# Adding the ALiBi term of the near-diagonal score tiles with identity products on TensorE instead of a pass on VectorE

## The chip, the cores and the metric

The kernel runs on the 8 cores of one Trainium2 chip, all with the same program. Four batch entries of 4096 tokens are split in two halves each: core 2b takes the first half of entry b, core 2b+1 the second half (fed to it in reversed token order). Each core computes 2048 tokens of output and needs the keys and values of all 4096. The metric is device time in microseconds of the slowest core. The cores don't exchange data.

## The reference, cut to what matters

One layer: a norm and a projection, a differential attention with an ALiBi bias, a short convolution beside it, an output projection, a gated addition and a final norm. What the change touches is the bias on the scores:

```python
def alibi_slopes(n_heads):
    h = jnp.arange(1, n_heads + 1, dtype=jnp.float32)
    return jnp.exp2(-8.0 * h / n_heads)            # 1/4, 1/16, 1/64, 1/256

def one_block(args):                               # q1, q2, k1, k2: (B,4,4096,64); v: (B,4,4096,128)
    ...
    dist = jnp.abs(qpos[:, None] - kpos[None, :]).astype(jnp.float32)
    bias = -slopes[:, None, None] * dist[None]
    s1 = jnp.einsum('bhqd,bhkd->bhqk', q1_blk, k1).astype(jnp.float32) * scale + bias
    s2 = jnp.einsum('bhqd,bhkd->bhqk', q2_blk, k2).astype(jnp.float32) * scale + bias
    probs = jax.nn.softmax(s1, axis=-1) - lam * jax.nn.softmax(s2, axis=-1)
    return jnp.einsum('bhqk,bhkv->bhqv', probs.astype(v.dtype), v)
```

## The kernel before, in words

The program has three stages: norms and projections (to about 384 us of the trace), attention (384 to 910 us), and the output projection with the gate and the last norm. Every engine has its instructions in one fixed order, that of the Python code, and waits are semaphore counts written out by hand (`need` waits for the token that `mark` gave).

**Attention.** A unit is one head h (0 to 3) with one chunk qc (0 to 3) of 512 queries; there are 16 units, head by head. A tile is one block of 128 keys against the unit's 512 queries. The keys of a unit fall in up to three groups, taken in this order: A (blocks ahead of the queries), B (blocks behind them), C (the 4 blocks that overlap the chunk). Blocks so far off that their weight is nil are left out: head 0 has 4 tiles each in A and B, head 1 up to 14, heads 2 and 3 have all. There are 396 tiles in all, and 64 of them are of group C. In A and B the bias is a number for each key (a column of `biasA` or `biasB`), and a factor for each query (`fAB`) is put on the group's sum afterwards. In group C the sign of q - k changes within a block, so the bias is a whole matrix, a shifted 128x512 piece of `T_unit` (|q - k|) times -slope.

**The loop.** Iteration i calls `emit_S(i)` and then `emit_PV(i - 2)`:

- S (L648, L650): two matmuls, one for each half of the differential pair, each on 64 of TensorE's rows, into one of two buffers `psS` of 128x1024. They wait until the buffer of tile i - 2 has been read.
- Groups A and B: ScalarE takes the exponential straight from `psS` (L672) into one of three buffers `ET`.
- Group C: VectorE first computes `T_unit * (-slope) + psS` (L658) into a buffer `DG` in SBUF, which frees `psS`; ScalarE takes the exponential from `DG` (L664).
- PV (L732): eight matmuls of 128x129, into three accumulators `psA`; the first tile of a group waits until VectorE has taken the last group out of `psA`.

**At the end of a group** VectorE empties `psA`: three copies into `STG` (L757) after A and B, followed three iterations later by eight scaling operations (L777 or L781, function `scaled_acc`); three additions into `OACC` (L743) after C. Then `finalize_part1` normalises the unit on VectorE (L678 to L695) and GpSimd (L698 to L703), and its part 2, taken up at the end of the seventh iteration, has four transposes on TensorE (L711) and one operation on VectorE (L715).

What sets the order on VectorE around a group C: L658 of a tile is queued when its S is issued, and that is two iterations ahead of the PV of the same iteration number; so L658 of the first two C tiles stands ahead of the copies L757 that empty the B group.

**At the start** GpSimd fills `T_unit` (L217), ScalarE takes its absolute value (L224) and computes `fAB` (L226); then the norms begin: ScalarE squares a tile of x (L308), VectorE and GpSimd make the scale (L312, L315), VectorE scales (L323). There are three buffers for x; the load of the fourth waits for the first L323.

Of the kernel before, what the change touches and what calls it, by code (L numbers as in the profile page):

```python
# [6 lines left out]
F32 = mybir.dt.float32  # L7
BF16 = mybir.dt.bfloat16
AF = mybir.ActivationFunctionType
ALU = mybir.AluOpType  # L10
# [6 lines left out]
NH = 4  # L17
EPS = 1e-6
SLOPES = [2.0 ** (-8.0 * (h + 1) / NH) for h in range(NH)]
# [59 lines left out]
def build_program(debug=None):  # L79
# [25 lines left out]
    with es:  # L105
        PE = Eng(nc, es, "pe", nc.tensor)
        ACT = Eng(nc, es, "act", nc.scalar)
        DVE = Eng(nc, es, "dve", nc.vector)
# [4 lines left out]
        def sb(name, shape, dt):  # L113
            return es.enter_context(nc.sbuf_tensor(name, shape, dt))
# [9 lines left out]
        QT = QTF[:].rearrange("p (h s) -> p h s", h=NH)  # L124
# [23 lines left out]
        uhalo = sb("uhalo", [128, 4], F32)  # L148

        T_unit = sb("T_unit", [128, 896], F32)  # L150
        iotaA = sb("iotaA", [128, 13], F32)
        iotaB = sb("iotaB", [128, 32], F32)
        iotaF = sb("iotaF", [128, 8], F32)
# [70 lines left out]
        ACT.mark(ACT.eng.activation(out=T_unit[:], in_=T_unit[:], func=AF.Abs))  # L224
        for h in range(NH):
            ACT.mark(ACT.eng.activation(out=fAB[:, h, :], in_=iotaF[:], func=AF.Exp, scale=-SLOPES[h]))  # L226

        cv = Carver()
        HT = cv.take([128, 8, SO], BF16)
# [346 lines left out]
        cv = Carver()  # L576
        MIXA = cv.take([128, NH, SO], BF16)
        ET = [cv.take([128, 1024], BF16) for _ in range(3)]
        DG = [cv.take([128, 1024], F32) for _ in range(2)]
        OACC = [cv.take([128, 8, 129], F32) for _ in range(2)]  # L580
        OT = [cv.take([128, 4, 128], F32) for _ in range(2)]
        ON = [cv.take([128, 4, 128], F32) for _ in range(2)]
# [18 lines left out]
        with pes:  # L601
# [41 lines left out]
            def emit_S(i):  # L643
                t = tiles[i]
                h, qc, kt = t["h"], t["qc"], t["kt"]
                b = i % 2
                PE.need(psS_free[b])
                PE.eng.matmul(psS[b][:, 0:512], lhsT=KT[0:64, h, kt * 128:(kt + 1) * 128], rhs=QT[0:64, h, qc * 512:(qc + 1) * 512],  # L648
                              start=True, stop=True)
                tk_s = PE.mark(PE.eng.matmul(psS[b][:, 512:1024], lhsT=KT[64:128, h, kt * 128:(kt + 1) * 128],  # L650
                                             rhs=QT[64:128, h, qc * 512:(qc + 1) * 512], start=True, stop=True))
                e = i % 3
                if t["g"] == "C":
                    g_ = dgi[0] % 2
                    dgi[0] += 1
                    off = 384 - 128 * (kt - 4 * qc)
                    DVE.need(tk_s, dg_free[g_])
                    tk_d = DVE.mark(DVE.eng.scalar_tensor_tensor(  # L658
                        out=DG[g_][:].rearrange("p (j q) -> p j q", j=2),
                        in0=T_unit[:, off:off + 512].unsqueeze(1).to_broadcast([128, 2, 512]), scalar=-SLOPES[h],  # L660
                        in1=psS[b][:].rearrange("p (j q) -> p j q", j=2), op0=ALU.mult, op1=ALU.add))
                    psS_free[b] = tk_d
                    ACT.need(tk_d, et_free[e])
                    tk_E[i] = ACT.mark(ACT.eng.activation(out=ET[e][:], in_=DG[g_][:], func=AF.Exp, bias=negM[:], scale=1.0))  # L664
                    dg_free[g_] = tk_E[i]
                else:
                    if t["g"] == "A":
                        bias = biasA[:, h, 4 * qc - kt:4 * qc - kt + 1]
                    else:
                        bias = biasB[:, h, kt - 4 * qc:kt - 4 * qc + 1]  # L670
                    ACT.need(tk_s, et_free[e])
                    tk_E[i] = ACT.mark(ACT.eng.activation(out=ET[e][:], in_=psS[b][:], func=AF.Exp, bias=bias, scale=1.0))  # L672
                    psS_free[b] = tk_E[i]

            def finalize_part1(unit, h, qc, tks):
                u = unit % 2
# [425 lines left out]
```

How the kernel before makes its waits and increments, by code:

```python
    def mark(self, instr):  # L31
        self.cnt += 1
        instr.then_inc(self.sem, 1)
        return (self.sem, self.cnt, self.name)
# [4 lines left out]
    def need(self, *tks):  # L39
        for tk in tks:
            if tk is None:
                continue
            if isinstance(tk, list):
                self.need(*tk)
                continue
            sem, val, name = tk
            if self.waited.get(name, 0) >= val:
                continue
            self.eng.wait_ge(sem, val)
            self.waited[name] = val
# [9 lines left out]
    def dma(self, q, out, in_, **kw):  # L60
        ins = q.eng.dma_start(out=out, in_=in_, **kw)
        self.cnt += 16
        ins.then_inc(self.sem, 16)
        return (self.sem, self.cnt, self.name)
```

## Time and profile before

| | |
|---|---|
| time, median of 3 runs | 1095.93 us (1093.63 to 1096.71) |
| the profiled execution: its time | 1097.29 us |
| its span on the slowest core (core 4) | 1096.1 us |
| spans of the 8 cores | 1085.1 to 1096.1 us |
| PE busy | 889.8 us (81%) |
| VectorE (DVE) busy | 567.0 us (52%) |
| ScalarE (ACT) busy | 602.1 us (55%) |
| chain that ended last, by engine | PE 57%, DVE 20%, issue 9%, ACT 5%, DMA 5% |

PE is TensorE. The shares are averages over three stages with different limits, so the stage is looked at by itself below. A matmul's row tells its time from start to end; matmuls overlap, so the spacing of starts is what one costs. PEclk is the granted clock as a share of 2.4 GHz: 0.50 is 1.2 GHz.

### The profile page before, as it was taken

Reading aid. Unit: us, or ns where it says so; the run is one execution under the profiler, and the core shown is the slowest. Engines: PE = TensorE matmul, PEld = TensorE weight load, DVE = VectorE, ACT = ScalarE, POOL = GpSimd, SP = SyncE. Lnnn points to the kernel's source line nnn. Section 1 sums busy time; section 2 is a strip of 40 time slices with the busy share of each in tenths; the row PEclk is TensorE's granted clock in tenths of the full one; section 3 lists DMA queues with packets and bytes.
Section 4 is the critical chain, followed back from the end, with each engine's and each line's share of the span. In section 5 each row is a group of like instructions: output and inputs, shape, how many; then the busy total and the mean of one; then the engine's idle time right before and its main releaser. Section 6 shows DMA issues by size and latency. Waiting matters only on the chain.

```text
span 1096.1 us, 17942 instructions; the slowest of 8 cores (1085.1 to 1096.1 us)
## 1 busy us (share of the span) xinstructions
PE 889.8 (81%) x6408; PEld 470.0 (43%) x6408; DVE 567.0 (52%) x1076; ACT 602.1 (55%) x709; POOL 122.8 (11%) x154
## 2 busy tenths in 40 slices
PE   0397889999999776778888888888888883799994
PEld 0253444444444333444554454554554451444442
DVE  1476773442666668755435326424424423467775
ACT  2243555112111166677887886887897881344443
POOL 3121210111100020000000000000000000022221
PEclk9999999999999988798988997998897996899997
DMA  8732412444400092000000000000000002323332
GB/s 167 164 116 96 136 58 39 39 39 39 40 1 1 1 130 44 1 1 1 1 2 1 2 1 1 1 1 1 1 1 1 2 1 80 112 97 115 116 131 81
DMA packets 37926, 51.10 MB, mean 47 GB/s; under 512 B 18512, under 2 KB 29392, under 8 KB 37840
## 3 DMA queue, kind: packets, MB, share of 16 engines
q0 software_dynamic: 25504, 13.11, 10.3%
q1 hardware_dynamic: 12336, 36.85, 10.1%
q8 instruction: 53, 0.87, 0.3%
q14 instruction: 33, 0.27, 0.1%
HBM read 54.67 MB, written 8.39 MB: 58 GB/s over the span
## 4 chain that ended last, share of the span: by engine, by line
PE 57%; DVE 20%; issue 9%; ACT 5%; DMA 5%; POOL 2%; DVEq 1%; SPq 1%; ACTq 0%; POOLq 0%
PE psA L732 15%; PE psP L363 14%; PE psS L648 9%; PE psG L929 5%; PE psP L408 5%; PE psY L885 5%; DMA ARENA<-x 3%; DVE ARENA L658 3%; DVE ARENA L757 3%; ACT ARENA L664 1%; DVE ARENA L743 1%; DVE ARENA L687 1%; ACT QT L918 1%; DVE ARENA L781 1%; PE psO L711 1%
## 5 line engine op out<-in xcount | busy, mean ns | idle before, releaser
L732 PE MATMUL psA<-VA,ARENA 128*128 128x129 bf16 x3168 | 284.9, 235 | 55.5 <-DVE ARENA L757 29.9
L672 ACT ACTIVATE ARENA<-psS,biasB 128x1024 bf16<-128x1024 f32 x248 | 255.0, 1144 | 49.6 <-PE psS L650 49.5
L732 PEld LDWEIGHTS psA<-VA,ARENA 128*128 128x128 bf16 x3168 | 200.0, 103 | 172.9 <-issue 167.2
L363 PE MATMUL psP<-ARENA 128*128 128x512 bf16 x1024 | 232.8, 381 | 5.3 <-DVE ARENA L544 4.2
L648 PE MATMUL psS<-QT,KT 64*128 64x512 bf16 x396 | 163.4, 413 | 27.7 <-DVE MIXC L561 8.2
L658 DVE SCALAR_TENSOR_TENSOR ARENA<-T_unit,psS 128x1024 f32<-128x1024 f32 x64 | 75.7, 1216 | 175.8 <-PE psS L650 175.4
L650 PE MATMUL psS<-QT,KT 64*128 64x512 bf16 x396 | 166.5, 421 | 0.0
L363 PEld LDWEIGHTS psP<-ARENA 128*128 128x128 bf16 x1024 | 98.5, 98 | 122.6 <-issue 11.8
L672 ACT ACTIVATE ARENA<-psS,biasA 128x1024 bf16<-128x1024 f32 x84 | 88.2, 1111 | 19.9 <-PE psS L650 19.9
L664 ACT ACTIVATE ARENA<-ARENA,negM 128x1024 bf16<-128x1024 f32 x64 | 73.1, 1148 | 47.4 <-DVE ARENA L658 46.5
L648 PEld LDWEIGHTS psS<-QT,KT 64*128 64x128 bf16 x396 | 37.1, 94 | 86.3 <-issue 72.6
L335 PE MATMUL psT<-ident_b,ARENA 128*128 128x128 bf16 x256 | 22.3, 238 | 54.9 <-DVE ARENA L346 26.1
L929 PE MATMUL psG<-ARENA,QT 128*128 128x512 bf16 x256 | 58.4, 381 | 6.0 <-ACT QT L918 6.0
L381 DVE TENSOR_REDUCE mx_all<-psM 128x1 f32<-128x512 f32 x48 | 33.1, 690 | 49.5 <-PE psM L378 49.3
L408 PE MATMUL psP<-ARENA 128*128 128x512 bf16 x256 | 58.4, 380 | 0.0
L698 POOL TENSOR_SCALAR vsq<-ssq 128x4 f32<-128x4 f32 x16 | 3.1, 192 | 487.5 <-DVE ssq L695 487.5
L308 ACT ACTIVATE ARENA<-ARENA 128x1024 bf16<-128x1024 f32 x32 | 33.8, 1057 | 34.0 <-DMA ARENA<-x 33.9
L757 DVE COPY ARENA<-psA 128x387 f32<-128x387 f32 (+1 forms) x84 | 38.0, 509 | 23.2 <-PE psA L732 22.4
L390 ACT ACTIVATE KT<-psP 128x512 bf16<-128x512 f32 x32 | 19.1, 597 | 50.9 <-PE psP L363 50.9
L335 PEld LDWEIGHTS psT<-ident_b,ARENA 128*128 128x128 bf16 x256 | 17.8, 106 | 63.5 <-issue 61.1
L918 ACT ACTIVATE QT<-psT 128x1024 bf16<-128x1024 bf16 x16 | 16.4, 1024 | 48.9 <-PE psT L914 48.9
L315 POOL TENSOR_TENSOR rstd_all<-v_all,mhalf 128x1 f32<-128x1 f32 x32 | 30.5, 954 | 113.3 <-DVE v_all L312 113.3
(109 smaller groups left out, 946.4 us busy)
## 6 DMA issues: line engine op xcount, KB each, us to landing
ARENA<-x SPq DMA_DIRECT2D x32, 512.0 KB, 3.5
KT<-x SPq DMA_DIRECT2D x16, 512.0 KB, 4.2
y<-VA SPq DMA_DIRECT2D x16, 512.0 KB, 2.9
ARENA<-w_in POOLq DMA_DIRECT2D x4, 1024.0 KB, 26.4
ARENA<-w_in POOLq DMA_DIRECT2D x16, 256.0 KB, 8.7
ARENA<-w_out POOLq DMA_DIRECT2D x2, 1024.0 KB, 14.7
ARENA<-w_g POOLq DMA_DIRECT2D x2, 1024.0 KB, 26.2
KT<-p SPq DMA_DIRECT2D x4, 512.0 KB, 10.3
```

The costliest lines, as they stand in the source:

```text
L335: ins = PE.eng.transpose(out=psT[s2][:, c * 128:(c + 1) * 128], in_=XN[s2][:, c * 128:(c + 1) * 128], identity=ident_b[:])
L363: ins = PE.eng.matmul(psP[s][:], lhsT=WB[buf][:, c, wcol0:wcol0 + 128], rhs=HT[:, c, tokc * 512:(tokc + 1) * 512], start=(c == 0), stop=(c ...
L408: ins = PE.eng.matmul(psP[s][:], lhsT=HT[:, c, tl * 128:(tl + 1) * 128], rhs=WB[buf][:, c, :], start=(c == 0), stop=(c == 7))
L648: PE.eng.matmul(psS[b][:, 0:512], lhsT=KT[0:64, h, kt * 128:(kt + 1) * 128], rhs=QT[0:64, h, qc * 512:(qc + 1) * 512], start=True, stop=True)
L650: tk_s = PE.mark(PE.eng.matmul(psS[b][:, 512:1024], lhsT=KT[64:128, h, kt * 128:(kt + 1) * 128], rhs=QT[64:128, h, qc * 512:(qc + 1) * 512 ...
L658: tk_d = DVE.mark(DVE.eng.scalar_tensor_tensor(out=DG[g_][:].rearrange("p (j q) -> p j q", j=2), in0=T_unit[:, off:off + 512].unsqueeze(1) ...
L664: tk_E[i] = ACT.mark(ACT.eng.activation(out=ET[e][:], in_=DG[g_][:], func=AF.Exp, bias=negM[:], scale=1.0))
L672: tk_E[i] = ACT.mark(ACT.eng.activation(out=ET[e][:], in_=psS[b][:], func=AF.Exp, bias=bias, scale=1.0))
L732: ins = PE.eng.matmul(acc_region(r), lhsT=ET[e][:, j * 512 + sb_ * 128: j * 512 + (sb_ + 1) * 128], rhs=VA[:, kt, h, :], start=(t["first"] ...
L757: tk_ = DVE.mark(DVE.eng.tensor_copy(out=STG[sg_][:, 3 * bk:3 * bk + nreg, :], in_=psA[bk][:, 0:nreg * 129].rearrange("p (r d) -> p r d", ...
L885: ins = PE.eng.matmul(psY[:, half_ * 512:(half_ + 1) * 512], lhsT=lhs, rhs=WOUT[:, c, half_ * 512:(half_ + 1) * 512], start=(c == 0), stop ...
L929: ins = PE.eng.matmul(psG[:, half_ * 512:(half_ + 1) * 512], lhsT=X1NT[s][:, c, :], rhs=WG[:, c, half_ * 512:(half_ + 1) * 512], start=(c ...
```

## The change

Three tensors are made at the start: `T_unit` is split in a bf16 part `T_hi` and a bf16 remainder `T_lo`, and `nsI` holds, for each head, the identity times -slope in bf16. In a group C tile TensorE adds the bias itself: after the two S matmuls, four more matmuls (`nsI` against a 512-column piece of `T_hi`, then of `T_lo`, for each half of `psS`) accumulate on the same buffer. ScalarE then takes the exponential from `psS` as in the other groups, and the pass on VectorE and the buffers `DG` are gone. `psS` is freed by the exponential instead of by VectorE.

```diff
+        DVE.need(ACT.last(), tk_idb)
+        t_hi = DVE.mark(DVE.eng.tensor_copy(out=T_hi[:], in_=T_unit[:]))
+        DVE.need(t_hi)
+        DVE.mark(DVE.eng.tensor_tensor(out=T_lo[:], in0=T_unit[:], in1=T_hi[:], op=ALU.subtract))
+        for h in range(NH):
+            tk_nsI = DVE.mark(DVE.eng.tensor_scalar(out=nsI[:, h, :], in0=ident_f[:], scalar1=-SLOPES[h], scalar2=None, op0=ALU.mult))
...
+                if isC:
+                    off = 384 - 128 * (kt - 4 * qc)
+                    PE.need(tk_nsI)
+                    for j in range(2):
+                        PE.eng.matmul(psS[b][:, j * 512:(j + 1) * 512], lhsT=nsI[:, h, :], rhs=T_hi[:, off:off + 512],
+                                      start=False, stop=False, skip_group_check=True)
+                        ins = PE.eng.matmul(psS[b][:, j * 512:(j + 1) * 512], lhsT=nsI[:, h, :], rhs=T_lo[:, off:off + 512],
+                                            start=False, stop=True, skip_group_check=True)
+                tk_s = PE.mark(ins)
...
-                if t["g"] == "C":
...
-                    DVE.need(tk_s, dg_free[g_])
-                    tk_d = DVE.mark(DVE.eng.scalar_tensor_tensor(
-                        out=DG[g_][:].rearrange("p (j q) -> p j q", j=2),
-                        in0=T_unit[:, off:off + 512].unsqueeze(1).to_broadcast([128, 2, 512]), scalar=-SLOPES[h],
-                        in1=psS[b][:].rearrange("p (j q) -> p j q", j=2), op0=ALU.mult, op1=ALU.add))
-                    psS_free[b] = tk_d
-                    ACT.need(tk_d, et_free[e])
-                    tk_E[i] = ACT.mark(ACT.eng.activation(out=ET[e][:], in_=DG[g_][:], func=AF.Exp, bias=negM[:], scale=1.0))
```

Line numbers of the kernel after are 7 higher from `emit_PV` on: L739 is L732, L750 is L743, L764 is L757, L784 and L788 are L777 and L781, L722 is L715.

TensorE, one C tile of the first unit, and the PV that follows it. Before (`psA0` to `psA2` are the three accumulators):

```order
L648 MATMUL psS0<-QT,KT 128x512
L650 MATMUL psS0<-QT,KT 128x512
L732 MATMUL psA0<-VA,ARENA 128x129 x3
L732 MATMUL psA1<-VA,ARENA 128x129 x3
L732 MATMUL psA2<-VA,ARENA 128x129 x2
```

After:

```order
L659 MATMUL psS0<-QT,KT 128x512 x2
L666 MATMUL psS0<-T_hi,nsI 128x512
L668 MATMUL psS0<-T_lo,nsI 128x512
L666 MATMUL psS0<-T_hi,nsI 128x512
L668 MATMUL psS0<-T_lo,nsI 128x512
L739 MATMUL psA0<-VA,ARENA 128x129 x3
L739 MATMUL psA1<-VA,ARENA 128x129 x3
L739 MATMUL psA2<-VA,ARENA 128x129 x2
```

Four matmuls of 512 columns now stand between the S pair of a C tile and the PV of the tile two before it.

VectorE around the group C of the second unit (head 0, qc 1). Before:

```order
L715 SCALAR_TENSOR_TENSOR ARENA<-psO,sublns,SGA 128x512
L777 TENSOR_SCALAR ARENA<-ARENA,fAB 128x129 x8
L658 SCALAR_TENSOR_TENSOR ARENA<-T_unit,psS 128x1024 x2
L757 COPY ARENA<-psA 128x387 x2
L757 COPY ARENA<-psA 128x258
L658 SCALAR_TENSOR_TENSOR ARENA<-T_unit,psS 128x1024 x2
L781 SCALAR_TENSOR_TENSOR ARENA<-ARENA,fAB 128x129 x8
L743 TENSOR_TENSOR ARENA<-psA,ARENA 128x387 x2
L743 TENSOR_TENSOR ARENA<-psA,ARENA 128x258
```

After:

```order
L722 SCALAR_TENSOR_TENSOR ARENA<-psO,sublns,SGA 128x512
L784 TENSOR_SCALAR ARENA<-ARENA,fAB 128x129 x8
L764 COPY ARENA<-psA 128x387 x2
L764 COPY ARENA<-psA 128x258
L788 SCALAR_TENSOR_TENSOR ARENA<-ARENA,fAB 128x129 x8
L750 TENSOR_TENSOR ARENA<-psA,ARENA 128x387 x2
L750 TENSOR_TENSOR ARENA<-psA,ARENA 128x258
```

The four passes L658 are gone; two of them stood ahead of the copies that empty `psA` for the C group.

VectorE at the start of the program. Before:

```order
L213 TENSOR_SCALAR neglam<-lamt 128x1
L214 TENSOR_SCALAR sublns<-subln_s 128x1
L312 TENSOR_SCALAR v_all<-ss_all 128x1 x2
L323 TENSOR_SCALAR ARENA<-ARENA,rstd_all 128x1024
L312 TENSOR_SCALAR v_all<-ss_all 128x1
```

After:

```order
L216 TENSOR_SCALAR neglam<-lamt 128x1
L217 TENSOR_SCALAR sublns<-subln_s 128x1
L231 CAST T_hi<-T_unit 128x896
L233 TENSOR_TENSOR T_lo<-T_unit,T_hi 128x896
L235 TENSOR_SCALAR nsI<-ident_f 128x128 x4
L321 TENSOR_SCALAR v_all<-ss_all 128x1 x2
L332 TENSOR_SCALAR ARENA<-ARENA,rstd_all 128x1024
```

Six operations, the first of which waits for ScalarE's last `fAB`, now stand ahead of the first scale and the first scaled tile of x.

## Rows read from the trace of the kernel before

**Rows 1.** Busy time by stage; columns: engines' busy us, PEclk, DMA share, GB/s.

```profile
0.00:384.50 384.50, 312.88 (x1648) 147.05 (x1648) 204.97 (x334) 117.94 (x215) 51.07 (x68) 1.00 0.35 67
384.50:910.20 525.70, 430.81 (x4020) 253.20 (x4020) 250.92 (x613) 414.20 (x396) 38.50 (x51) 0.90 0.07 10
```

**Rows 2.** Timeline of ScalarE amid a B group of head 3: start us, us, instruction.

```profile
798.69 14.18 ACT L672 ACTIVATE ARENA<-psS,biasB 128x1024 bf16<-128x1024 f32 x14 [0.22 <-PE psS L650]
```

**Rows 3.** Timeline just after a C group, TensorE waiting for nothing; with one VectorE operation.

```profile
830.16 0.39 PE L648 MATMUL psS<-QT,KT 64*128 64x512 bf16 x1
...
830.48 0.63 PE L732 MATMUL psA<-VA,ARENA 128*128 128x129 bf16 x8
...
831.05 0.39 PE L648 MATMUL psS<-QT,KT 64*128 64x512 bf16 x1
...
831.97 0.69 DVE L693 TENSOR_TENSOR ARENA<-ARENA 128x512 f32<-128x512 f32 x1
```

**Rows 4.** Timeline of the C group of head 1, qc 0, to the next unit's fourth tile.

```profile
478.14 0.37 PE L648 MATMUL psS<-QT,KT 64*128 64x512 bf16 x1
...
478.71 2.35 DVE L658 SCALAR_TENSOR_TENSOR ARENA<-T_unit,psS 128x1024 f32<-128x1024 f32 x2 [6.15 <-PE psS L650]
...
480.98 1.35 DVE L757 COPY ARENA<-psA 128x387 f32<-128x387 f32 x3
481.68 1.07 PE L732 MATMUL psA<-VA,ARENA 128*128 128x129 bf16 x8 [1.21 <-DVE ARENA L757]
...
484.51 1.65 DVE L777 TENSOR_SCALAR ARENA<-ARENA,fAB 128x129 f32<-128x129 f32 x8
...
486.04 0.62 PE L732 MATMUL psA<-VA,ARENA 128*128 128x129 bf16 x8 [0.19 <-ACT ARENA L664]
...
487.31 1.36 DVE L743 TENSOR_TENSOR ARENA<-psA,ARENA 128x387 f32<-128x387 f32 x3 [1.15 <-PE psA L732]
...
489.03 0.39 PE L648 MATMUL psS<-QT,KT 64*128 64x512 bf16 x1
```

**Rows 5.** Busy time in 15 stretches of seven iterations from each C group's first S.

```profile
389.72:401.14 11.42, 8.06 (x71) 4.43 (x70) 9.11 (x19) 7.89 (x8) 0.24 (x1) 0.90 1.10 153
408.70:422.00 13.30, 9.26 (x73) 5.03 (x72) 11.87 (x28) 7.64 (x8) 0.00 (x0) 0.74 0.81 120
...
478.14:489.03 10.89, 7.29 (x71) 4.09 (x72) 9.00 (x19) 8.45 (x8) 0.00 (x0) 1.00 0.01 2
...
sum 174.22, PE 123.24 PEld 68.45 DVE 148.38 ACT 124.02 POOL 0.24; mean PE 8.22 PEld 4.56 DVE 9.89 ACT 8.27 POOL 0.02
```

**Rows 6.** The chain that ended last, first stage: a projection's eight matmuls of 128x512.

```profile
60.54 1.73 PE psP L363 x8
```

**Rows 7.** Timeline of the change from A to B in head 1, qc 2.

```profile
527.30 0.63 PE L732 MATMUL psA<-VA,ARENA 128*128 128x129 bf16 x8
...
528.04 1.36 DVE L757 COPY ARENA<-psA 128x387 f32<-128x387 f32 x3 [1.02 <-PE psA L732]
...
529.75 0.39 PE L648 MATMUL psS<-QT,KT 64*128 64x512 bf16 x1
```

**Rows 8.** Two iterations each, right behind four of the stretches of rows 5.

```profile
518.56:521.60 3.04, 3.04 (x22) 1.77 (x22) 2.69 (x10) 1.93 (x2) 0.00 (x0) 0.50 0.00 0
...
sum 12.17, PE 12.17 PEld 7.10 DVE 10.66 ACT 7.42 POOL 0.00; mean PE 3.04 PEld 1.77 DVE 2.66 ACT 1.85 POOL 0.00
```

**Rows 9.** Timeline of head 0, qc 1: the wait at its change from A to B.

```profile
406.14 1.07 PE L732 MATMUL psA<-VA,ARENA 128*128 128x129 bf16 x8 [1.84 <-DVE ARENA L757]
```

**Rows 10.** Timeline at the start, ScalarE and VectorE.

```profile
9.18 0.49 ACT L226 ACTIVATE fAB<-iotaF 128x8 f32<-128x8 f32 x4
...
10.89 0.15 DVE L312 TENSOR_SCALAR v_all<-ss_all 128x1 f32<-128x1 f32 x1 [1.86 <-ACT ARENA L308]
...
12.41 0.75 DVE L323 TENSOR_SCALAR ARENA<-ARENA,rstd_all 128x1024 bf16<-128x1024 f32 x1
```

**Rows 11.** The chain that ended last, at the start: the load of the fourth x tile.

```profile
13.30 11.64 DMA ARENA<-x
```

More of the change, by code:

```diff
@@ L150, in build_program @@
         T_unit = sb("T_unit", [128, 896], F32)
+        T_hi = sb("T_hi", [128, 896], BF16)
+        T_lo = sb("T_lo", [128, 896], BF16)
+        nsI = sb("nsI", [128, NH, 128], BF16)
         iotaA = sb("iotaA", [128, 13], F32)
@@ L578, in build_program @@
         ET = [cv.take([128, 1024], BF16) for _ in range(3)]
-        DG = [cv.take([128, 1024], F32) for _ in range(2)]
         OACC = [cv.take([128, 8, 129], F32) for _ in range(2)]
@@ L646, in emit_S @@
                 b = i % 2
+                isC = t["g"] == "C"
                 PE.need(psS_free[b])
[L648 to L651, printed above, removed]
@@ L652, in emit_S @@
-                e = i % 3
-                if t["g"] == "C":
-                    g_ = dgi[0] % 2
-                    dgi[0] += 1
-                    off = 384 - 128 * (kt - 4 * qc)
-                    DVE.need(tk_s, dg_free[g_])
-                    tk_d = DVE.mark(DVE.eng.scalar_tensor_tensor(
-                        out=DG[g_][:].rearrange("p (j q) -> p j q", j=2),
-                        in0=T_unit[:, off:off + 512].unsqueeze(1).to_broadcast([128, 2, 512]), scalar=-SLOPES[h],
-                        in1=psS[b][:].rearrange("p (j q) -> p j q", j=2), op0=ALU.mult, op1=ALU.add))
-                    psS_free[b] = tk_d
-                    ACT.need(tk_d, et_free[e])
-                    tk_E[i] = ACT.mark(ACT.eng.activation(out=ET[e][:], in_=DG[g_][:], func=AF.Exp, bias=negM[:], scale=1.0))
-                    dg_free[g_] = tk_E[i]
-                else:
[L667 to L673, printed above, removed]
@@ new lines, in emit_S @@
+                ins = None
+                for j in range(2):
+                    ins = PE.eng.matmul(psS[b][:, j * 512:(j + 1) * 512], lhsT=KT[64 * j:64 * j + 64, h, kt * 128:(kt + 1) * 128],
+                                        rhs=QT[64 * j:64 * j + 64, h, qc * 512:(qc + 1) * 512], start=True, stop=not isC,
+                                        skip_group_check=isC)
+                if isC:
+                    off = 384 - 128 * (kt - 4 * qc)
+                    PE.need(tk_nsI)
+                    for j in range(2):
+                        PE.eng.matmul(psS[b][:, j * 512:(j + 1) * 512], lhsT=nsI[:, h, :], rhs=T_hi[:, off:off + 512],
+                                      start=False, stop=False, skip_group_check=True)
+                        ins = PE.eng.matmul(psS[b][:, j * 512:(j + 1) * 512], lhsT=nsI[:, h, :], rhs=T_lo[:, off:off + 512],
+                                            start=False, stop=True, skip_group_check=True)
@@ new lines, in emit_S @@
+                tk_s = PE.mark(ins)
+                e = i % 3
+                if isC:
+                    bias = negM[:]
+                elif t["g"] == "A":
+                    bias = biasA[:, h, 4 * qc - kt:4 * qc - kt + 1]
+                else:
+                    bias = biasB[:, h, kt - 4 * qc:kt - 4 * qc + 1]
+                ACT.need(tk_s, et_free[e])
+                tk_E[i] = ACT.mark(ACT.eng.activation(out=ET[e][:], in_=psS[b][:], func=AF.Exp, bias=bias, scale=1.0))
+                psS_free[b] = tk_E[i]
```

## The prediction

> **What bounds the kernel now.** I read the busy time by stage first. The attention stage takes 525.70 of the 1096.1 us, with TensorE busy for 430.81, ScalarE for 414.20 and VectorE for 250.92 [rows 1]. No engine is full there, so the stage changes its limit as it goes, and I read it tile by tile. Amid a long group, ScalarE runs 14 exponentials in 14.18 us without a gap [rows 2]: 1.01 us a tile, and ScalarE is the limit. TensorE alone needs less. Where it waits for nothing, S starts at 830.16, PV at 830.48 and the next S at 831.05 [rows 3]: 0.32 for the S pair, 0.57 for PV, 0.89 in all (0.88 elsewhere). It has 0.12 us to spare in a tile.
>
> The C groups are another matter. From the first S of a C group to the fourth S of the next unit are seven iterations. At ScalarE's pace they would take 7.1 us; in an undisturbed case they take 10.89 [rows 4, 5]. What the reader is to see in rows 4 is the order on VectorE: two passes L658 (2.35 us) run first, and the copies L757 that empty `psA` start only at 480.98, though the B group's last PV had long ended; the first C tile's PV waits 1.21 us for them. At the end, PV of the last C tile starts at 486.04, the additions L743 at 487.31, and the next unit's fourth S at 489.03, 2.99 us after that PV. Fifteen units have such a stretch (the last has no successor): together 174.22 us, and the four of head 0 are the dearest, 13.30 in the one shown [rows 5], since there L715 and L777 stand ahead of L658 too.
>
> **The change part by part.** *VectorE.* 64 passes of 1.17 us leave it (2.35 for two [rows 4]), 75 us. That isn't the gain; the gain is what waited for them.
>
> *TensorE.* 256 matmuls of 128x512 come in. No row has this very product; the nearest is the projection, eight matmuls of 128x512 in 1.73 us with a weight load for each [rows 6], 0.216 each. Four make 0.86 us for a C tile, 55 us in all, and all of it lies on TensorE's own path, in the order ahead of the next PV. The bounds: the S pair runs two 512-column matmuls in 0.32 [rows 3], 0.16 each, since each uses half of the rows; `nsI` uses all 128, so I take 0.216. The low end would save another 64 x 4 x 0.056 = 14 us. At 1.2 GHz each costs twice 0.216.
>
> The Trainium skill says otherwise of such a stream: "TensorE: Matmul & The Clock Gate", section "Back-to-back issue gap", puts 512-column matmuls in a real kernel at about 131 ns each, and 216 ns only for isolated ones. Rows 6 show a stream of just this kind at 216 ns, so the trace disagrees; by the page the sum would fall by 64 x 4 x 0.085 = 22 us.
>
> *One stretch, step by step, at full clock.* Let the first S of the C group be 0. A C iteration is 0.32 + 0.86 + 0.56 = 1.74. C0 starts at 0, C1 at 1.74, and in C1 the B group's last PV starts at 1.74 + 1.18 = 2.92. With VectorE free, the copies start 0.74 after that PV's start and the S behind the waiting PV 1.71 after the copies' start [rows 7]: copies at 3.66, that S not before 5.37. C2 starts at 3.48 and its own S and bias take until 4.66, so most of the copies is now hidden, and C3 starts at 5.37 instead of 5.22. Then C3 takes until 7.11 and the next unit's first iteration 0.88, until 7.99. The exponential of C3 can start at about 6.8 and lasts 1.13, so the last C tile's PV starts at about 8.42 rather than 8.31. From there the additions set the pace as before: 2.99 us to the fourth S [rows 4]. Together 11.41. That is more than the undisturbed 10.89 and less than head 0's 13.30: TensorE takes up, with work of its own, nearly the time in which it waited. What is late next is TensorE itself in the four C tiles, and the additions L743 behind them, which the change doesn't touch. Fifteen stretches: 15 x 11.41 = 171.15 against 174.22 [rows 5], **-3.1**.
>
> *The first stretch.* It has a mean clock of 0.90 over 11.42 us [rows 5], so 2.3 us at 1.2 GHz, at its start, right after the pause between stages. TensorE is the limit there now, which costs half: **+1.1**.
>
> *The clock behind a stretch.* In four of the fifteen the clock is at 0.50 in the two iterations that follow; they take 12.17 us together [rows 8], where 8 x 0.89 = 7.1 would do: 5.1 us. What came ahead were the two waits in the stretch. The first goes, the second (for L743) stays, and ahead of it TensorE is now busy without a gap. I take two of fifteen instead of four: **-2.5**, and keep none (-5.1) and ten (+7.6) as ends.
>
> *The clock ahead of a stretch.* In head 0, TensorE waits 1.84 us for the copies at the change from A to B [rows 9], two or three iterations ahead of C, in three units. If the clock falls after such a wait, the slow part now meets C tiles in which TensorE is the limit; a slow part as long as the one of rows 8 (3.04 us) then costs 1.5. I count half of the three, **+2.3** (0 to 4.6).
>
> *The start.* Six operations come in ahead of the first L312. They wait for ScalarE's last `fAB` (9.18 + 0.49 = 9.67 [rows 10]). From nearest rows: the cast of 896 columns like L323's 0.75 for 1024, 0.66; the subtraction like L693's 0.69 for 512 [rows 3], 1.21; four products of 128 columns like L777's 1.65 for eight [rows 4], 0.82; three waits of about 0.1. They end at about 12.7, and L312 would have started at 10.89. The first L323 comes some 1.3 us late (12.41 before), and the load of the fourth x tile, on the chain, waits for it [rows 10, 11]. That load takes 11.64 us because three weight loads run beside it, and a later start gives those the bandwidth, so part of the delay is given back: **+1.0** (0 to 2.7). The wait holds back nothing else: VectorE's next work is that L312.
>
> *At nothing:* the exponential reads `psS` instead of SBUF, in C tiles in which ScalarE has gaps anyway; the last unit ends with the same L743 and the same finish.
>
> Sum: -3.1 + 1.1 - 2.5 + 2.3 + 1.0 = **-1.2 us**. On the profiled execution's 1097.29 that gives 1096.1; that execution lies 1.36 above the median of 1095.93, so on the median it is **1094.7**.
>
> **The rivals.** About 0.3% (3.3 us) is what a measurement here can tell from no change.
>
> *The clock stays up.* With the first wait gone the C group is dense, and no stretch may be followed by a slow part; no wait of head 0 may slow a C group either, and the start may be hidden in the weight loads: -3.1 + 1.1 - 5.1 = -7.1, **1088.8**. For it: the first stage, dense, holds PEclk 1.00 [rows 1], and the stretch of rows 4, in which the clock stayed at 1.00, had 1.21 us of waiting in the middle. Against it: the wait for L743 is as long as before.
>
> *The clock falls at the wait for L743.* If it falls there in ten stretches instead of four, each costs 1.27 in the two iterations behind it: +7.6; with all three of head 0 (4.6) and the full start (2.7), -3.1 + 1.1 + 7.6 + 4.6 + 2.7 = +12.9, **1108.8**. It ends above 0.3% from about six stretches on, with the rest as I forecast (4 x 1.27 = 5.1 above my sum, +3.9). For it: in this trace one of the waits was enough in the stretch ahead of 518.56 [rows 8]. Against it: most stretches have both waits now, and eleven of fifteen are followed by full clock.
>
> *A bias product costs 0.13 instead of 0.22 us*, the page's rule above: -1.2 - 22 = **1072.9**. Rows 6 speak against it.
>
> That the change doesn't do what it says can't be: the four products stand in the order right behind their S pair, and no pass on VectorE is left.
>
> **How the numbers follow.** The forecast (the clock behaves about as it did) 0.46, the clock stays up 0.30, the clock falls 0.21, the cheap product 0.03. The forecast's own range is about 1092 to 1099, almost all within 0.3%. Faster by over 0.3%: 0.30 + 0.03 and 0.02 of the forecast's lower edge, 0.35; within 0.3%: 0.44; slower: 0.21. The range that leaves out some 0.2 reaches past most of the first rival and through the lighter half of the second: 1087 to 1103. The unknown prices lie inside it: the start up to +2.7, head 0 up to +4.6; only the low end of the bias product (-14) would leave it.
>
> **What would show it right or wrong.** In the trace after, a C tile's iteration should take 1.74 us, with four 512-column matmuls at 0.216 each; the copies that empty `psA` should start within 0.8 us of the start of the B group's last PV; an undisturbed stretch should take 11.4 in every head; the two iterations behind it 0.88 each, or 1.52 in two or three cases; VectorE's six operations should end near 12.7 us. The stretches of head 0 should gain some 4 us and the other eleven lose some 2.5. I would be wrong if the iteration were far from 1.74 (the product's price), if slow parts fell on C groups outside head 0, or if the fourth x tile came later than 2.7 us after its old time.

## The result, and the profile after

The kernel after takes 1105.88 us, the kernel before 1096.18 us beside it on the same chip: a ratio of 1.0091 with a 95% interval of 1.008 to 1.0102. The forecast was 1094.7 us with a range of 1087 to 1103. The change is slower by 9.7 us, and the prediction was wrong: in sign, and the range ended below the time.

The profiled execution of after took 1105.81 us; its slowest core is core 7, with a span of 1104.6 us (1094.0 to 1104.6 over the eight). The page's busy times, and the two stages that answer to [rows 1] (busy us, PEclk, DMA share, GB/s):

```profile
PE 927.9 (84%) x6664; PEld 484.8 (44%) x6664; DVE 497.8 (45%) x1018; ACT 599.6 (54%) x709; POOL 123.5 (11%) x154
```

```profile
0.00:383.80 383.80, 314.27 (x1648) 147.27 (x1649) 206.99 (x340) 117.98 (x215) 50.80 (x68) 0.99 0.36 67
383.80:921.00 537.20, 469.81 (x4276) 268.45 (x4276) 180.58 (x551) 411.59 (x396) 38.50 (x51) 0.94 0.07 10
```

The first stage ends where it ended. Attention takes 537.20 us on this core instead of 525.70. In it VectorE lost 70 us of work (75 forecast). TensorE ran the 256 matmuls that were to come in (x4276 for x4020), though its busy time grew by 39 and not by 55, and the mean clock rose from 0.90 to 0.94. The work moved as planned, and the clock is better than forecast, yet the stage is longer.

Where the time lies is told best by means over the eight cores, since the cores differ by up to 11 us. I cut each core's span at the C groups, in the way of [rows 5]: a "stretch" runs from a C group's first S to the fourth S of the next unit, and fifteen of them are added up.

| mean of 8 cores, us | before | after | forecast change | change |
|---|---|---|---|---|
| to the first S of attention | 383.8 | 383.2 | +1.0 | -0.6 |
| the 15 stretches | 174.3 | 181.3 | -3.1 + 1.1 + 2.3 = +0.3 | +7.0 |
| the rest of attention | 339.5 | 342.3 | -2.5 | +2.8 |
| last C group to the start of its last addition | 10.5 | 11.2 | 0 | +0.7 |
| behind it | 183.0 | 182.8 | 0 | -0.2 |

Two terms carry the miss: the stretches (6.7 us above their forecast) and the rest of attention (5.3 above).

**The stretches.** Windows of core 7 that answer to [rows 5], five of the fifteen and the sum of all:

```profile
388.83:401.30 12.47, 11.33 (x87) 5.75 (x87) 4.59 (x15) 7.79 (x8) 0.25 (x1) 0.91 1.12 154
409.30:422.32 13.02, 11.68 (x87) 5.69 (x86) 7.44 (x24) 7.47 (x7) 0.00 (x0) 0.91 0.56 78
...
478.58:490.01 11.43, 10.31 (x89) 5.55 (x88) 4.56 (x15) 8.31 (x8) 0.00 (x0) 1.00 0.01 1
508.64:520.69 12.05, 10.72 (x86) 5.52 (x87) 5.13 (x15) 8.33 (x8) 0.00 (x0) 1.00 0.00 0
544.13:556.11 11.98, 10.65 (x86) 5.49 (x87) 5.10 (x15) 8.34 (x8) 0.00 (x0) 1.00 0.01 1
...
sum 181.69, PE 161.38 PEld 83.14 DVE 81.42 ACT 121.86 POOL 0.25; mean PE 10.76 PEld 5.54 DVE 5.43 ACT 8.12 POOL 0.02
```

The stretch at 478.58 is the one that I worked out step by step, against [rows 4]: 11.43 us, where 11.41 was forecast. The two below it are at full clock as well and take 0.6 more. The difference isn't one of heads: all three units with qc = 0 in heads 1 to 3 take 11.42 to 11.44, the other eight of these heads 11.97 to 12.41 (the two over 12.1 also wait longer for the additions). Units with qc = 0 have no group A.

The timeline shows the step that differs. First the short stretch (TensorE's last PV of the B group, and VectorE's copies out of `psA`), then the whole of a long one, head 1, qc 1, with TensorE's and VectorE's rows:

```profile
481.53 0.62 PE L739 MATMUL psA<-VA,ARENA 128*128 128x129 bf16 x8
...
482.25 1.36 DVE L764 COPY ARENA<-psA 128x387 f32<-128x387 f32 x3 [9.46 <-PE psA L739]
```

```profile
508.64 0.39 PE L659 MATMUL psS<-QT,KT 64*128 64x512 bf16 x2
508.96 0.39 PE L666 MATMUL psS<-T_hi,nsI 128*128 128x512 bf16 x1
509.19 0.38 PE L668 MATMUL psS<-T_lo,nsI 128*128 128x512 bf16 x1
509.41 0.38 PE L666 MATMUL psS<-T_hi,nsI 128*128 128x512 bf16 x1
...
509.84 0.62 PE L739 MATMUL psA<-VA,ARENA 128*128 128x129 bf16 x8
510.39 0.39 PE L659 MATMUL psS<-QT,KT 64*128 64x512 bf16 x2
...
511.59 0.62 PE L739 MATMUL psA<-VA,ARENA 128*128 128x129 bf16 x8
512.14 0.39 PE L659 MATMUL psS<-QT,KT 64*128 64x512 bf16 x2
...
512.87 1.36 DVE L764 COPY ARENA<-psA 128x387 f32<-128x387 f32 x3 [12.28 <-PE psA L739]
...
513.57 1.07 PE L739 MATMUL psA<-VA,ARENA 128*128 128x129 bf16 x8
...
514.33 2.20 DVE L788 SCALAR_TENSOR_TENSOR ARENA<-ARENA,fAB 128x129 f32<-128x129 f32 x8
514.58 0.39 PE L659 MATMUL psS<-QT,KT 64*128 64x512 bf16 x2
...
517.62 0.63 PE L739 MATMUL psA<-VA,ARENA 128*128 128x129 bf16 x8
...
518.91 1.36 DVE L750 TENSOR_TENSOR ARENA<-psA,ARENA 128x387 f32<-128x387 f32 x3 [2.38 <-PE psS L659]
...
520.69 0.39 PE L659 MATMUL psS<-QT,KT 64*128 64x512 bf16 x2
```

The first two C iterations take 1.75 us each (508.64, 510.39, 512.14), and the bias products start 0.21 to 0.23 us apart: both as forecast. But the copies start at 512.87, 1.28 us after the start of the PV that ends the B group (511.59), where the short stretch has 0.72 (481.53 to 482.25). VectorE had been idle for 12.28 us, so no work of its own held it. The third iteration pays: 512.14 to 514.58 is 2.44 us.

**The rest of attention.** After a stretch the clock now rarely falls: of 15 stretches, 4.5 on the mean of the cores were followed by two iterations at 1.2 GHz before, 0.75 after. Nothing of it reached the end. The waits of TensorE say why. The transposes of part 2 wait for GpSimd (core 7 of after; us, times, longest):

```profile
PE psO L718 <- POOL ARENA L710: 29.4, 10, 9.4
```

The longest is the last unit's, behind the stretches. Of the fifteen units before it nine have such a wait in either kernel, together 17.5 us on the mean of the cores before and 20.3 after. Between a fourth S and the next C group both kernels do the same work. For head 1, qc 2, that stretch as a window on core 4 of before, and on cores 7 and 0 of after:

```profile
518.56:540.55 21.99, 19.75 (x196) 11.91 (x196) 7.39 (x23) 18.79 (x19) 2.24 (x3) 0.93 0.01 1
```

```profile
520.69:544.13 23.44, 20.03 (x195) 12.02 (x195) 7.39 (x23) 18.67 (x19) 2.24 (x3) 0.93 0.01 2
...
517.85:539.86 22.01, 18.61 (x196) 11.28 (x196) 7.39 (x23) 18.55 (x19) 2.24 (x3) 1.00 0.01 2
```

And the transposes in these windows, in the timelines of the same cores in the same order:

```profile
525.53 0.63 PE L711 MATMUL psO<-ident_f,ARENA 128*128 128x128 f32 x4 [1.19 <-POOL ARENA L703]
```

```profile
527.69 1.09 PE L718 MATMUL psO<-ident_f,ARENA 128*128 128x128 f32 x4 [2.29 <-POOL ARENA L710]
...
524.85 0.63 PE L718 MATMUL psO<-ident_f,ARENA 128*128 128x128 f32 x4 [2.29 <-POOL ARENA L710]
```

Before had two slow iterations at its start [rows 8] and then a wait of 1.19 us. Core 0 of after had full clock all through (1.00), waited 2.29 us, and took just as long: 22.01 against 21.99. TensorE ran faster up to a point that GpSimd sets: in the three windows the transposes start 6.97, 7.00 and 7.00 us after the fourth S. On core 7 the longer wait was followed by half clock (the transposes take 1.09 instead of 0.63), and the stretch is 1.43 us longer.

The other six units have a group A of only four tiles (qc 1 to 3 of head 0, qc 1 of the other heads). There TensorE's wait behind a stretch is the one at the change from A to B, for VectorE's copies, and the transposes come some 2 us later and find their data ready. Head 2, qc 1, from the fourth S to the C group, on cores 7 and 0 of before and on core 7 of after:

```profile
629.77:657.17 27.40, 25.59 (x256) 15.41 (x255) 7.30 (x23) 24.83 (x25) 2.24 (x3) 0.94 0.01 2
...
628.84:657.23 28.39, 25.43 (x257) 15.47 (x255) 7.33 (x24) 24.60 (x25) 2.24 (x3) 0.94 0.01 2
```

```profile
634.16:662.78 28.62, 25.63 (x257) 15.62 (x255) 7.33 (x24) 24.70 (x25) 2.24 (x3) 0.94 0.01 2
```

The wait at the change to B, and the transposes, in the same order:

```profile
634.73 1.07 PE L732 MATMUL psA<-VA,ARENA 128*128 128x129 bf16 x8 [0.64 <-DVE ARENA L757]
...
636.75 0.63 PE L711 MATMUL psO<-ident_f,ARENA 128*128 128x128 f32 x4
...
633.90 1.18 PE L732 MATMUL psA<-VA,ARENA 128*128 128x129 bf16 x8 [1.91 <-DVE ARENA L757]
...
636.39 1.06 PE L711 MATMUL psO<-ident_f,ARENA 128*128 128x128 f32 x4
```

```profile
639.21 1.07 PE L739 MATMUL psA<-VA,ARENA 128*128 128x129 bf16 x8 [1.91 <-DVE ARENA L764]
...
641.60 1.06 PE L718 MATMUL psO<-ident_f,ARENA 128*128 128x128 f32 x4
```

Core 7 of before has a slow part behind the stretch (3.04 us for its first two iterations, at 0.50); it shortens the wait to 0.64, and the clock is up at the transposes. The other two run those iterations at full clock (1.76 us on core 0, the same on core 7 of after), wait 1.91, run the transposes at half clock, and take 1.0 and 1.2 us longer. That holds for all of before: none of the 36 slow parts was followed by transposes at half clock, but 57 of the 84 stretches without one were. In after it is none of 6 and 68 of 114. So a slow part behind a stretch cost nothing, and where it was absent the clock was often down at the transposes instead.

All fifteen units by the kind of wait, their sums on the mean of the eight cores:

| sum over the units, a core | six units, wait at A to B: before | after | nine units, wait at the transposes: before | after |
|---|---|---|---|---|
| rest of attention, us | 97.6 | 100.1 | 237.0 | 237.1 |
| slow parts behind a stretch | 1.6 | 0 | 2.9 | 0.75 |
| transposes at half clock | 3.25 | 5.6 | 3.9 | 2.9 |

Nearly all of the +2.8 lies in the six units: they have 1.6 slow parts fewer behind their stretches and 2.4 transposes more at half clock, on the mean of the cores.

**The start.** VectorE's timeline, then the load of the fourth x tile in the chain that ended last:

```profile
9.90 0.63 DVE L231 CAST T_hi<-T_unit 128x896 bf16<-128x896 f32 x1 [0.74 <-ACT fAB L229]
10.64 1.09 DVE L233 TENSOR_TENSOR T_lo<-T_unit,T_hi 128x896 bf16<-128x896 f32 x1
...
11.65 0.63 DVE L235 TENSOR_SCALAR nsI<-ident_f 128x128 bf16<-128x128 f32 x4
```

```profile
14.12 12.09 DMA ARENA<-x
```

The six operations end at 12.28 us (12.7 forecast), and the fourth x load starts 0.82 us later than in [rows 11]. But [rows 11] are from core 4 and this is core 7. On the mean of the eight cores that load starts at 13.89 us, 13.77 before, and lands at 24.96, 25.28 before; from core to core its landing varies by over 2 us in either kernel. So no delay is seen, and the first S of attention comes no later.

### The profile page after: what moved, and what is told of

The parts are those of the page before. It is cut to its first block, busy times and chain, and to the rows that moved or that the text cites. A ratio compares the mean times of both kernels' runs of the same rounds, so it can differ in the third digit from the quotient of the medians.

```text
span 1104.6 us, 18162 instructions; the slowest of 8 cores (1094.0 to 1104.6 us)
## 1 busy us (share of the span) xinstructions
PE 927.9 (84%) x6664; PEld 484.8 (44%) x6664; DVE 497.8 (45%) x1018; ACT 599.6 (54%) x709; POOL 123.5 (11%) x154
## 3 DMA queue, kind: packets, MB, share of 16 engines
q1 hardware_dynamic: 12336, 36.85, 10.5%
## 4 chain that ended last, share of the span: by engine, by line
PE 64%; DVE 17%; issue 7%; DMA 5%; ACT 3%; POOL 2%; DVEq 1%; SPq 1%; ACTq 0%; POOLq 0%
PE psA L739 17%; PE psP L372 14%; PE psS L659 10%; PE psG L936 5%; PE psP L417 5%; PE psY L892 5%; DMA ARENA<-x 3%; PE psS L666 3%; DVE ARENA L764 2%; PE psS L668 2%; DVE ARENA L694 2%; DVE ARENA L750 2%; ACT QT L925 1%; DVE ARENA L690 1%; PE psO L718 1%
## 5 line engine op out<-in xcount | busy, mean ns | idle before, releaser
L739 PE MATMUL psA<-VA,ARENA 128*128 128x129 bf16 x3168 | 272.2, 228 | 35.6 <-DVE ARENA L764 14.6
L679 ACT ACTIVATE ARENA<-psS,biasB 128x1024 bf16<-128x1024 f32 x248 | 254.9, 1146 | 51.2 <-PE psS L659 51.2
L739 PEld LDWEIGHTS psA<-VA,ARENA 128*128 128x128 bf16 x3168 | 195.1, 100 | 148.4 <-issue 130.6
L659 PE MATMUL psS<-QT,KT 64*128 64x512 bf16 x792 | 162.7, 403 | 18.3 <-DVE MIXC L570 8.2
L764 DVE COPY ARENA<-psA 128x387 f32<-128x387 f32 (+1 forms) x84 | 38.1, 510 | 252.8 <-PE psA L739 248.9
L679 ACT ACTIVATE ARENA<-psS,negM 128x1024 bf16<-128x1024 f32 x64 | 71.3, 1114 | 57.2 <-PE psS L668 57.2
L659 PEld LDWEIGHTS psS<-QT,KT 64*128 64x128 bf16 x792 | 44.2, 93 | 74.0 <-issue 57.3
L666 PE MATMUL psS<-T_hi,nsI 128*128 128x512 bf16 x128 | 50.5, 394 | 0.0
L668 PE MATMUL psS<-T_lo,nsI 128*128 128x512 bf16 x128 | 49.8, 389 | 0.0
```

Of the source, the lines that this page charges most:

```text
L659: ins = PE.eng.matmul(psS[b][:, j * 512:(j + 1) * 512], lhsT=KT[64 * j:64 * j + 64, h, kt * 128:(kt + 1) * 128], rhs=QT[64 * j:64 * j + 64 ...
L666: PE.eng.matmul(psS[b][:, j * 512:(j + 1) * 512], lhsT=nsI[:, h, :], rhs=T_hi[:, off:off + 512], start=False, stop=False, skip_group_check ...
L668: ins = PE.eng.matmul(psS[b][:, j * 512:(j + 1) * 512], lhsT=nsI[:, h, :], rhs=T_lo[:, off:off + 512], start=False, stop=True, skip_group_ ...
L739: ins = PE.eng.matmul(acc_region(r), lhsT=ET[e][:, j * 512 + sb_ * 128: j * 512 + (sb_ + 1) * 128], rhs=VA[:, kt, h, :], start=(t["first"] ...
L764: tk_ = DVE.mark(DVE.eng.tensor_copy(out=STG[sg_][:, 3 * bk:3 * bk + nreg, :], in_=psA[bk][:, 0:nreg * 129].rearrange("p (r d) -> p r d", ...
```

## The experiments

The theory on the stretches: in the code VectorE waits first for TensorE's PV and then for `stg_free`, eight tokens of the scaling operations of group A, which are long satisfied. Eight waits, worked off one by one after the late one, would be the 0.56 us. In before, VectorE would have met the same waits while the passes L658 were still running or due, so that they cost nothing; removing the passes uncovers them. The rival: the bias products of the third tile, running at the same time, hold the copies up.

### Satisfied waits first, in after and in before

```diff
-                        DVE.need(tk_pv, stg_free[sg_])
+                        DVE.need(stg_free[sg_], tk_pv)
```

After with this one edit:

> The changed kernel, with one edit: the waits of the copies that empty the accumulators (L764) stand in another order, the staging buffer's eight waits ahead of the wait for TensorE. Theory one: in the changed kernel the copies of a C group start late because eight waits on VectorE's own counter are worked off only after TensorE's last PV (copies at 512.87, 1.28 us after that PV's start at 511.59, against 0.72 in units without a group A); before, they were worked off while the passes L658 ran. Then the third C iteration falls from 2.44 to 1.88 in the 11 units with a group A, and as much in the last unit: 12 x 0.56 = 6.7 us, from 1105.9 to about 1099. Rival: the copies are late for another reason (their reading of PSUM beside the bias products, or VectorE's start after a pause); then the iteration stays at 2.44 and the time at 1105.9.

Measured: 1100.36 us, 1.0040 times before (1.0024 to 1.0055); 5.5 us less than after. Head 1, qc 1 on core 4:

```profile
510.57 0.62 PE L739 MATMUL psA<-VA,ARENA 128*128 128x129 bf16 x8
511.12 0.39 PE L659 MATMUL psS<-QT,KT 64*128 64x512 bf16 x2
511.30 1.36 DVE L764 COPY ARENA<-psA 128x387 f32<-128x387 f32 x3 [10.99 <-PE psA L739]
...
513.01 0.39 PE L659 MATMUL psS<-QT,KT 64*128 64x512 bf16 x2
```

The copies now start 0.73 us after the PV, with the same bias products around them, and the iteration takes 1.89 us. Of the eleven stretches in heads 1 to 3 nine now take 11.41 to 11.50, with group A or without; the other two wait longer for the additions, as they do in after. The rival falls: the products of the third tile are still there. The stretches fall from 181.3 to 176.6 on the mean, 4.7 where eleven times 0.56 is 6.2: in head 0 the first C iteration now takes 2.8 us in all four units, at half clock, where on core 7 of after it is 2.46 in one and 1.96 in another.

Before with the same edit:

> The kernel before with the same edit of the copies' waits. Theory one: in the kernel before the eight waits lie under the passes L658 that VectorE still has to run, so the time doesn't change: 1096.2, within 0.2%. Rival: the eight waits cost the kernel before as much as the changed one; then it gains some 6 us and ends at 1090.

Measured: 1097.15 us, a ratio of 1.000 (0.9985 to 1.0015). The order of the two waits is worth nothing as long as the passes L658 stand ahead of the copies. So the cost wasn't new: it had been covered by what the change took away.

### The same edit at the additions too

The additions L750 at the end of a C group have the same pair of waits, and they are late in both kernels, 1.29 us after the PV (517.62 to 518.91 above). After, with the first edit and:

```diff
-                        DVE.need(tk_pv, unit_evac[unit])
+                        DVE.need(unit_evac[unit], tk_pv)
```

> The changed kernel with the copies' eight waits ahead of the wait for TensorE, as in x1_waits_first, and the same for the additions L750 that empty the C group. Theory one: L750 starts 1.28 us after the start of the C group's last PV for the same reason (517.62 and 518.91), and its eight waits on VectorE's counter can be worked off before that PV ends, since the scaling operations they wait for are long done (they end at 516.53). Then every stretch loses another 0.5 us in its last iteration (2.32 to about 1.8), and 16 x 0.5 = 8 us go: from 1100.4 to about 1092.5. Part of it may be given back at the transposes, whose wait begins earlier by as much as VectorE does, so nothing is lost there. Rival: L750's start is set by something else; then the iteration stays at 2.32 and the time at 1100.

Measured: 1090.69 us, 0.9949 times before (0.9928 to 0.9969), 15.2 us less than after. Head 1, qc 1 on core 4:

```profile
512.55 0.63 PE L739 MATMUL psA<-VA,ARENA 128*128 128x129 bf16 x8
...
513.29 1.36 DVE L750 TENSOR_TENSOR ARENA<-psA,ARENA 128x387 f32<-128x387 f32 x3 [1.83 <-PE psA L739]
```

The additions start 0.74 us after the PV, and a stretch takes 10.88. With both edits after is 0.5% faster than before as it stands. The additions of before have the same late waits, and before with both edits wasn't run, so whether the change itself gains then stays open.

### One product instead of two

TensorE's price, the largest number in the working. |q - k| - 255 is at most 256 in size for every entry of `T_unit`, so bf16 holds it in one part; the 255 goes into the exponential's bias.

```diff
+            DVE.mark(DVE.eng.tensor_scalar(out=T_hi[:], in0=T_unit[:], scalar1=-255.0, scalar2=None, op0=ALU.add))
...
-                        PE.eng.matmul(psS[b][:, j * 512:(j + 1) * 512], lhsT=nsI[:, h, :], rhs=T_hi[:, off:off + 512],
-                                      start=False, stop=False, skip_group_check=True)
-                        ins = PE.eng.matmul(psS[b][:, j * 512:(j + 1) * 512], lhsT=nsI[:, h, :], rhs=T_lo[:, off:off + 512],
+                        ins = PE.eng.matmul(psS[b][:, j * 512:(j + 1) * 512], lhsT=nsI[:, h, :], rhs=T_hi[:, off:off + 512],
                                             start=False, stop=True, skip_group_check=True)
...
-                    bias = negM[:]
+                    bias = biasC[:, h:h + 1]
```

> The changed kernel with one bias product for each half instead of two: the distance less 255 lies between -255 and 256 and is exact in bf16, and the constant 255 x slope goes into the bias of the exponential; T_lo is gone. The waits are those of the changed kernel. Theory: a bias product costs its 0.216 us on TensorE's path, so a C iteration falls from 1.75 to 1.31, and a stretch from the first C tile to the next unit's fourth tile by 1.3 us (11.97 to 10.67, 11.43 to 10.1): 15 x 1.3 = 20 us and some 1.5 more in head 0, where half clock doubles the price; 1105.9 falls to about 1085. Rival: the group is held by the copies and the additions on VectorE, not by TensorE; then less than a third of that is gained and the time stays above 1098.

Measured: 1082.96 us, 0.988 times before (0.9855 to 0.9905), 22.9 us less than after. Head 1, qc 1 on core 4:

```profile
502.20 0.39 PE L658 MATMUL psS<-QT,KT 64*128 64x512 bf16 x2
...
503.52 0.39 PE L658 MATMUL psS<-QT,KT 64*128 64x512 bf16 x2
503.84 0.60 PE L665 MATMUL psS<-T_hi,nsI 128*128 128x512 bf16 x2
...
512.88 0.39 PE L658 MATMUL psS<-QT,KT 64*128 64x512 bf16 x2
```

The iteration is 1.32 us, 0.43 less than with two products: each costs some 0.216, and the whole of it lies on the path. The mean of the stretches falls by 19.5 us, to 161.8. That part of the working holds, and with one product the change is a gain even with the late copies in it.

### The transposes taken up later, in before and in after

On the rest of attention, the theory: slow parts behind a stretch vanished, but they had been hidden under the wait at the transposes, so their worth was nil. If the transposes come three iterations later, that wait is gone, and the fewer slow parts of after should show in the rest of attention. The rival: slow parts cost what I charged, and something else in the rest grew by 5 us.

```diff
-                pending.append([7, part2])
+                pending.append([10, part2])
```

Before with it, then after with it:

> The kernel before with the transposes taken up after ten iterations instead of seven. With that edit the changed kernel's time outside the stretches fell from 342.3 to 307.9 us (mean of the cores). Theory two: in the kernel before, the slow parts behind a stretch (about five a core, 1.27 us each) were hidden under the transposes' wait; with the wait gone they cost their full price. Then the time outside the stretches falls less here, to 312 to 316 us, above the changed kernel's 307.9, where it was 2.8 below without the edit; and the two iterations behind a stretch stand at 1.52 in several units. The whole: 1096.3 - 25 = about 1071. Rival: the 2.8 us came from the phase in which the clock happens to fall; then the order of the two doesn't turn: at or below 307.9, about 1064.

> The changed kernel with the four transposes of the finished unit (part 2 of the finalisation) taken up after ten iterations instead of seven. Outside the stretches that I forecast, the changed kernel takes 342.3 us (mean of the cores) where the kernel before takes 339.5, though slow parts behind the stretches are all but gone. Theory two: those slow parts cost the kernel before nothing, since TensorE waits for the finalisation at the transposes anyway (10 waits, 29.4 us in the changed kernel, 27 before); without them the wait is longer and the clock falls after it more often. Then taking the transposes up later removes the waits and the slow parts behind them: 25 to 35 us less, 1071 to 1081. Rival: the difference is the phase in which the clock happens to fall, and the transposes' wait is made up later by ScalarE's pace; then the time falls by less than 10 us.

Measured: 1062.78 us for before with it, 0.9695 times before (0.9675 to 0.9715); 1075.05 us for after with it, 0.9805 (0.9774 to 0.9835). TensorE's waits at the transposes in the latter, where only the last unit's is left:

```profile
PE psO L718 <- POOL ARENA L710: 9.4, 1, 9.4
```

And the stretch of head 1, qc 2 from the fourth S to the C group, first in before with the edit, then in after with it (core 6 of each):

```profile
510.70:531.73 21.03, 19.98 (x195) 11.98 (x195) 7.30 (x23) 18.65 (x19) 2.24 (x3) 0.92 0.01 2
```

```profile
514.86:534.67 19.81, 18.67 (x194) 11.37 (x195) 7.30 (x23) 18.45 (x19) 2.24 (x3) 1.00 0.01 2
```

With the wait gone, the same slow part that cost nothing (21.99 against 22.01 above) costs 1.22 us. The rest of attention takes 309.2 us in before with the edit and 307.9 in after with it, -1.3 where it was +2.8. In the nine units whose transposes had waited, the difference went from +0.2 to -2.0; there 2.1 stretches a core are followed by a slow part in the one and 0.5 in the other, and 1.6 slow parts of 1.2 us are 2.0. In the five of them in which some cores of before with the edit have a slow part and others don't, it costs 1.1 to 1.3 us. The six units still wait at the change from A to B. In five of them the cores with a slow part are the shorter ones, by 0.1 to 1.2 us; in the sixth no core has one. There after takes 0.7 more (2.5 without the edit). So the theory holds where the wait was taken away, and not for all slow parts: I had expected 312 to 316 us for the rest in before with the edit and 1071 in all, and the total lies nearer to the rival's 1064. The stretches of before shrank too (174.3 to 171.1).

The change itself costs 12.3 us with late transposes (1075.05 against 1062.78), and the stretches make it: 183.6 against 171.1. Of these 12.5 us 4.5 lie in head 0, where the transposes now fall between the third and the fourth C tile.

### All of it together

After with the waits in order in both places, one product, and late transposes. The single gains against after are 15.2 + 22.9 + 30.8 = 68.9 us, so 1037 if they add up.

> The changed kernel with one bias product, both sets of eight waits put first and the transposes after ten iterations. If the prices add up: 1075.1 (late transposes) - 22.9 (one product) - 5.5 (copies' waits) - 8 (additions' waits) = about 1039. If the clock or ScalarE's pace takes some back, 1045. Rival, that VectorE's finalisation is late again at the change from A to B and takes the gains: above 1050.

Measured: 1030.90 us, 0.940 times before (0.9379 to 0.9421): faster than both kernels, and 31.9 us faster than before with late transposes alone. Before with late transposes and ordered waits at the additions wasn't run. The attention stage on its slowest core:

```profile
382.40:844.60 462.20, 425.88 (x4147) 247.66 (x4148) 184.22 (x548) 409.77 (x396) 38.88 (x51) 0.98 0.08 12
```

Attention takes 462.20 us instead of 525.70, at a clock of 0.98; a stretch there takes 9.57 to 9.63 in heads 1 to 3. The gains add up and 6 us more: on the mean of the cores the stretches take 146.9 us where the single gains give 148.9, and the rest of attention 305.6 where they give 309.9. Why they give more together isn't shown.

## Why the prediction was wrong, point by point

**The term "15 x 11.41" failed at one step:** "With VectorE free, the copies start 0.74 after that PV's start". The 0.74 was taken from [rows 7], a change from A to B, where nothing stands in `stg_free` that VectorE hadn't met. At a change to C behind groups A and B, eight satisfied waits follow the late one and cost 0.56 us together, some 0.07 us each if they share it evenly. Two of the signs that the prediction had named show it: the copies did not start within 0.8 us, and an undisturbed stretch was not 11.4 in every head. In units with qc = 0 the step holds, and so did the whole sum (11.43). Eleven of the fifteen stretches have the eight waits: 11 x 0.56 = 6.2 of the 6.7 us that the stretches lie above their forecast. The last unit, without a stretch of its own, has them too, most of its +0.7. Ordering the waits gave 5.5 us back. By heads, the eleven stretches of heads 1 to 3 lost 7.3 us where some 2.5 was forecast, and the four of head 0 gained 0.2; the "some 4" for these doesn't come out of the prediction's own terms, which give 51.2 (the four on core 4) - 4 x 11.41 - 1.1 - 2.3 = 2.2.

**"The clock behind a stretch, -2.5" failed in its worth, not in its count.** I forecast two slow parts instead of four; on the mean of the cores there were 0.75 instead of 4.5. But a slow part behind a stretch ends in TensorE's next wait, for GpSimd at the transposes or for VectorE's copies at the change from A to B, and I charged it without asking what TensorE waits for next. At the transposes the wait grew by 2.8 us on the mean (17.5 to 20.3) as the slow parts went, and the nine units with that wait gained nothing. The rest still grew by 2.8, since a stretch with full clock behind it is often followed by half clock at the transposes: 8.5 of them a core instead of 7.1. Core against core in the same unit of before that costs 1.4 us (the mean of 14 units), so some 2.0 of the 2.8. This is worked out from the cores of two executions, not shown by a run of its own; the remaining 0.8 is open.

**"The clock ahead of a stretch, +2.3" and "the first stretch, +1.1" held.** The first stretch took 12.47, 1.04 over the undisturbed one. The +2.3 came out by another count: I had half of the three units at 1.5 each, and all three have a slow part, at less. In head 0's other three units on core 7 the half clock costs 1.06, 0.71 and 0.21 in the first C iteration (2.81, 2.46 and 1.96 for 1.75) and 0.36 in a third one, 2.3 in all; the mean of the cores is 2.2.

**TensorE's price held:** 1.75 for 1.74 us, 0.216 a product, as [rows 6] have it. The Trainium skill, "TensorE: Matmul & The Clock Gate", section "Back-to-back issue gap", puts such a matmul in a real kernel at about 131 ns. The trace of after disagrees too: its products start 0.21 to 0.23 us apart.

**"The start, +1.0" was too dear:** the six operations ended 0.4 us earlier than I summed, and on the mean of the cores the fourth x load started 0.1 us later and landed 0.3 earlier. I had read its delay from one core.

**"At nothing: the last unit ends with the same"** missed 0.7 us, for the reason of the first term.

**The rivals.** "The clock falls at the wait for L743" ended near the measured time (1108.8), but for a reason that isn't the one at work: it wants ten slow parts behind the stretches, and there were 0.75. "The clock stays up" came true as a state of the clock and was worth nothing. What I lacked was a rival in which the copies stay late. My list of what had stood ahead of the copies had the operations of VectorE's queue, and not its waits.

**Two readings of the rows.** The prediction calls the four stretches of head 0 the dearest; its first, 11.42, is shorter than two of heads 1 and 3 (11.79). And the stretch ahead of 518.56 [rows 8] doesn't show that one wait is enough for the clock to fall: TensorE waited there for the copies (1.34 us) and for L743 (0.59). Neither enters the sum.

## What to carry to other kernels

Work that is removed from a queue also removes a cover: ask what lay under it, satisfied waits among it, and write waits with the late one last. A stall is worth only what remains of it at the next wait of the same engine, so follow the engine to that wait before a price is put on the stall. Where a pass on a half idle engine is replaced by work on the engine that sets the pace, the gain is the old wait less the new work, here close to nil before the details; halve the new work, or move the next wait, before judging the idea.

## What the runs showed of the hardware that I had not expected

Eight waits that are already satisfied cost VectorE about 0.55 us when they stand behind one that isn't (1.28 against 0.73 us from a PV's start to the copies), and nothing when they stand ahead of it with time to spare (0.73, and 0.72 where there are none). At the C group's end the same pair costs as much (1.29 against 0.74).

TensorE's clock fell in fewer places when it had more to do: half clock inside the stretches went from 47.7 us per core to 6.0, while the stretches grew by 7.0 us. A higher granted clock was no sign of a shorter time here. And a slow part taken away at one place often came back behind the next wait (57 of 84 and 68 of 114 stretches, against none of 42 that had one).
